# A hybrid encoder block on eight cores: four column pairs of the first own tile computed within the last prefix tile

## The diff under test

The first four of the first own tile's six pairs are computed inside the last prefix tile's program: on TensorE two before and after that tile's `front`, two around its last `state_in`; on ScalarE and VectorE between the operations of the last scan and of the output of the tile's last chunk. Their accumulators are the four buffers `x_tok`, so the wait for the last scan goes. The flag is applied to the two halos by operations of their own, each as soon as its halo is complete. In all prefix tiles the last columns of the scans are kept by VectorE, one copy for each pair of blocks, and GpSimd's conversions are regrouped.

```diff
     def xb_acc(ti, u):
-        if ti < F0:
-            return spare[i % 3][:, (u % 2) * T:(u % 2 + 1) * T]
+        if ti <= F0:
+            return (spare[i % 3] if ti < F0 else x_tok[i % 4])[:, (u % 2) * T:(u % 2 + 1) * T]
         return gen[:, 2 * (i % 4) + u % 2, :]
...
-        return ("lx_sc", ti - 1, 7) if ti == F0 else ("nm_h", 1, ti, 3)
+        return ("nm_h", 1, ti, i if ti == F0 else 3)
...
 # TensorE, last_tile
             ri(ti, 6)
             ri(ti, 7)
-
+            k, w = weights(ti, "xb", 2)
+            xb_pair(nx, 0, w)
             front(ti, 3)
+            xb_pair(nx, 1, w)
+            tally.same(("w_free", k), ("xb", nx, 10))
+
             y_off(ti, 3)
             y_diag(ti, 3)
             state_in(ti, 1)
+            k, w = weights(ti, "xb", 0)
+            xb_pair(nx, 2, w)
+            xb_pair(nx, 3, w)
...
 # ScalarE, last_tile
             lru_exps(ti, 3)
+            xb_in(nx, 0)
             lru_roots(ti, 3)
             seg_exps(ti, 3)
+            xb_in(nx, 1)
+            xb_in(nx, 2)
             y_square(ti, 3)
             y_r(ti, 3)
+            xb_out(nx, 0)
+            xb_in(nx, 3)
+            xb_out(nx, 1)
...
 # VectorE
+        def lru_keep(ti, p):
+            q = 8 + 2 * (p % 2)
+            dve.wait_ge(*on("lx_sc", ti, 2 * p + 1))
+            if MODES[ti] == "H":
+                mm = dve.do.tensor_copy(out=lru2[:, 2 * p:2 * p + 2, :], in_=gen[:, q:q + 2, T - 2:T])
+            else:
+                mm = dve.do.tensor_copy(out=lru_h[:, 2 * p:2 * p + 2].unsqueeze(2), in_=gen[:, q:q + 2, T - 1:T])
+            mm.then_inc(*up("v_lru", "lx_hc", ti, 2 * p + 1))
...
 # VectorE, last_tile (a lru_keep also behind each of the other scans of the prefix tiles)
             lru_ix(ti, 3)
+            xb_conv(nx, 0)
+            mask(ti, 3)
             lru_b(ti, 3)
             lru_scan(ti, 3)
-            mask(ti, 3)
+            lru_keep(ti, 3)
+            mix_weights(ti, 3)
             y_scale(ti, 3)
-            mix_weights(ti, 3)
+            xb_conv(nx, 1)
             y_sum(ti, 3)
             state(ti, 1)
+            xb_conv(nx, 2)
             flagged(ti)
             y_norm(ti, 3)
+            xb_conv(nx, 3)
...
 # GpSimd, prefix tiles
                     before_s(ti + 1)
-                    lru_keep(ti, 0)
                     convert(2)
-                    lru_keep(ti, 1)
                     before_l(ti + 1)
-                    convert(2)
-                    lru_keep(ti, 2)
-                    convert(2)
-                    lru_keep(ti, 3)
-                    convert(2)
+                    convert(6)
```

More of the change, by code:

```diff
@@ L246, in xb_pr @@
             return (2, 3, 0, 1, 3, 2)[i]
-        return 3 - i % 2 if ti < F0 else i % 4
+        return 3 - i % 2 if ti < F0 else i % 2 if ti == F0 else i % 4
     def xcf(ch):
@@ L490, in state_in @@
                 if MODES[ti] != "F" and s == 0:
-                    b = 6 + g
+                    b = (4 if MODES[ti] == "H" else 6) + g
                     take(b, ("st", ti, s, g), ("st_a", ti, s, g))
@@ L665, in last_tile @@
             xs_T(ti, 1, 5)
-            lx_ahead(ti, 1)
+            lx_kept(ti, 3)
+            sums(ti, 6)
             ri(ti, 4)
@@ L672, in last_tile @@
                 k, w = weights(ti, "z", h)
-                z_chunk(ti, 3, h, k, w, 6 + h)
-            sums(ti, 4)
+                z_chunk(ti, 3, h, k, w, 7 - h)
             state_in(ti, 0)
@@ L683, in last_tile @@
             state_in(ti, 1)
+            k, w = weights(ti, "xb", 0)
+            xb_pair(nx, 2, w)
+            xb_pair(nx, 3, w)
+            tally.same(("w_free", k), ("xb", nx, 2))
         def norm2_T(ti, j):
@@ L707, in own_tile @@
                 dt_in(ti, 6)
[L708 to L712, removed]
+            for h in (1,) if ti == F0 else (2, 0, 1):
                 k, w = weights(ti, "xb", h)
@@ L717, in own_tile @@
                         tally.same(("w_free", k), ("xb", ti, u0))
+            if ti == F0:
+                y_T(ti - 1, 3)
+                decays(ti, 7)
             k, w = weights(ti, "z", 0)
@@ L949, in xb_out @@
                 act.wait_ge(*on("xst", ti - 1, 3))
+            if ti == F0:
+                act.wait_ge(*on("yd", ti - 1, 3, 1))
             for u in (u0, u1):
@@ L989, in lru_gate @@
                 act.wait_ge(*on("xb_fn", ti, XB_LAST + 1))
+                if ti == F0:
+                    act.wait_ge(*on("lx_sc", ti - 1, 7))
             elif ti > 0:
@@ L1029, in gates_out @@
             if m < 4:
-                act.wait_ge(*on("nm_h", 1, ti, m))
+                act.wait_ge(*on("xb_fn", ti, XB_LAST + 1) if ti == F0 else on("nm_h", 1, ti, m))
                 if ti > F0:
@@ L1169, in last_tile @@
             xs_out(ti, 3)
-            z_out(ti, 3, 0)
-            z_out(ti, 3, 1)
             lru_exps(ti, 2)
@@ L1175, in last_tile @@
             lx_cast(ti, 3)
+            z_out(ti, 3, 0)
+            z_out(ti, 3, 1)
             lru_gates(ti, 3)
@@ L1188, in own_tile @@
                 dt_out(ti)
-            for i in range(6):
-                if i_f == 0 and i == 4:
+            for i in range(4 if i_f == 0 else 0, 6):
+                if i_f == 0 and i == 5:
                     y_T_out(ti - 1, 3)
@@ L1194, in own_tile @@
                 xb_in(ti, i)
-                if i_f == 0 and i == 1:
-                    decays_out(ti)
-                if 0 < i < 5:
+                if i_f == 0:
+                    xb_out(ti, i - 2)
+                elif 0 < i < 5:
                     xb_out(ti, i - 1)
+            if i_f == 0:
+                decays_out(ti)
             z_out(ti, 0, 0)
@@ L1470, in lru_scan @@
                                           op0=ALU.mult, op1=ALU.add).then_inc(*up("v_lru", "lx_sc", ti, ch))
+        def lru_keep(ti, p):
[6 more added lines that the diff above has]
+            mm.then_inc(*up("v_lru", "lx_hc", ti, 2 * p + 1))
+            tally.same(("lx_hc", ti, 2 * p), ("lx_hc", ti, 2 * p + 1))
         def lru_y(ti, p):
@@ L1584, in flagged, with flagged_halo @@
             dve.wait_ge(*on("lx_hc", ti, 7))
-            for out, t in ((lru_h[:], lru2[:, :, 1]), (halo_s[:, :, :], halo_s[:, :, :]), (halo_l[:, :, :], halo_l[:, :, :]), (ssm_state[:], ssm_state[:])):
+            for out, t in ((lru_h[:], lru2[:, :, 1]), (ssm_state[:], ssm_state[:])):
                 dve.do.tensor_scalar(out=out, in0=t, scalar1=flag[:, 0:1], scalar2=None, op0=ALU.mult).then_inc(*up("v_ssd", "flagged"))
             dve.wait_ge(*on("flagged"))
+        def flagged_halo(halo, event, *after):
+            dve.wait_ge(*on(*after))
+            dve.do.tensor_scalar(out=halo[:, :, :], in0=halo[:, :, :], scalar1=flag[:, 0:1], scalar2=None, op0=ALU.mult).then_inc(*up("v_in", event))
         def B_out(ti):
@@ L1600, in prefix_tile @@
             lru_scan(ti, 0)
+            lru_keep(ti, 0)
             norm_h(1, nx, 2)
@@ L1607, in prefix_tile @@
             lru_scan(ti, 1)
+            lru_keep(ti, 1)
             xb_conv(nx, 0)
@@ L1618, in prefix_tile @@
             lru_scan(ti, 2)
+            lru_keep(ti, 2)
             dt_a(nx)
@@ L1637, in last_tile @@
             xb_conv(ti, 5)
+            flagged_halo(halo_s, "flag_s", "xb_in", ti, XB_LAST)
             lru_b(ti, 0)
             lru_scan(ti, 0)
+            lru_keep(ti, 0)
             norm_h(1, nx, 2)
@@ L1646, in last_tile @@
             lru_scan(ti, 1)
+            lru_keep(ti, 1)
+            split(ti)
             for j in range(3):
@@ L1652, in last_tile @@
             state(ti, 0)
+            flagged_halo(halo_l, "flag_l", "lx_in", ti, 6)
             lru_b(ti, 2)
             lru_scan(ti, 2)
+            lru_keep(ti, 2)
             xs_decay(ti, 3)
-            split(ti)
             lru_ix(ti, 3)
+            xb_conv(nx, 0)
+            mask(ti, 3)
             lru_b(ti, 3)
             lru_scan(ti, 3)
-            mask(ti, 3)
+            lru_keep(ti, 3)
+            mix_weights(ti, 3)
             y_scale(ti, 3)
-            mix_weights(ti, 3)
+            xb_conv(nx, 1)
             y_sum(ti, 3)
             state(ti, 1)
+            xb_conv(nx, 2)
             flagged(ti)
             y_norm(ti, 3)
+            xb_conv(nx, 3)
         def own_tile(ti):
@@ L1672, in own_tile @@
                 dt_a(ti)
-            for i in range(6):
+            for i in range(4 if ti == F0 else 0, 6):
                 xb_conv(ti, i)
-                if ti == F0 and i == 0:
-                    decays(ti)
+            if ti == F0:
+                decays(ti)
+                dve.wait_ge(*on("lx_sc", ti - 1, 7))
             B_out(ti)
@@ L1831, in before_s @@
         def before_s(ti):
-            s = ("ready",) if ti == 0 else ("flagged",) if ti == F0 else ("xb_in", ti - 1, XB_LAST)
+            s = ("ready",) if ti == 0 else ("flag_s",) if ti == F0 else ("xb_in", ti - 1, XB_LAST)
             taps = [("xb_tap", ti - 1, 7, 2)] if ti > 0 else []
@@ L1836, in before_l @@
         def before_l(ti):
```

(11 more changed lines are left out.)

## The program it belongs to

```
h = rmsnorm(x);  u = h @ w_in          # columns: z | x,B,C | dt | ly | lx | gates
xbc = silu(causal_dwconv4(u_xbc))       # 12 blocks of 128 columns: x 0-7, B 8-9, C 10-11
y_a = ssd_chunked(x, dt, B, C) + d*x;  y_a = rmsnorm_groups(y_a * silu(u_z))
xc  = causal_dwconv4(u_lx)              # 8 blocks of 128 columns
r, i = sigmoid(block_diag(xc))          # a = exp(-8 r softplus(-lambda))
h_t = a_t*h_(t-1) + sqrt(1-a_t^2)*i_t*xc_t;   y_b = h * gelu(u_ly)
m = sigmoid(g_a)*(y_a @ P_a) + sigmoid(g_b)*(y_b @ P_b);  x = x + rmsnorm(m @ w_out)
x = x + rmsnorm((gelu(dwconv3(h2 @ up_gate)) * dwconv3(h2 @ up_val)) @ w_down)
```

## Baseline

| what | value |
|---|---|
| time, median of 3 | 1749.01 us (1748.31 to 1750.52) |
| the profiled execution: its own time | 1751.21 us |
| its span on the slowest core | 1749.5 us |
| busy share of the span: TensorE, VectorE, ScalarE, GpSimd | 84%, 74%, 64%, 8% |
| last stretch of the last prefix tile, 410 to 429.92 us: TensorE and VectorE busy | 6.87 us and 13.69 us of 19.92 us |
| first pairs of the first own tile, 429.92 to 454 us: the same | 16.06 us and 19.35 us of 24.08 us |
| TensorE's granted clock in these two stretches | 0.56 and 0.85 of full |

### Its profile

The page is one execution under the profiler, slowest core; times in us unless marked ns, Lnnn a source line. Parts: engine busy times, 40 slices in busy tenths (PEclk is TensorE's granted clock), DMA queues, the critical chain, the costliest instruction groups (busy, mean ns, idle before and its releaser), DMA issues.

```text
span 1749.5 us, 26979 instructions; the slowest of 8 cores (1743.6 to 1749.5 us)
## 1 busy us (share of the span) xinstructions
PE 1463.2 (84%) x8830; PEld 760.6 (43%) x8830; DVE 1300.8 (74%) x1998; ACT 1111.4 (64%) x2093; POOL 137.7 (8%) x230
## 2 busy tenths in 40 slices
PE   3665676664898989999889899998989998898997
PEld 1232333322444557744445544444454444445443
DVE  2777787866799468848995795789669668975892
ACT  2787887875599265526992653589366537963651
POOL 5031222111000100000010000000100000000000
PEclk9877687866999989999999999999999999999999
DMA  9999999999422524553225355532524651235342
GB/s 208 137 228 120 123 121 122 124 150 139 116 97 73 170 72 145 167 186 130 97 97 169 121 186 175 174 110 79 169 94 157 208 192 49 98 136 177 124 165 96
DMA packets 80525, 240.72 MB, mean 138 GB/s; under 512 B 5506, under 2 KB 51970, under 8 KB 60292
## 3 DMA queue, kind: packets, MB, share of 16 engines
q1 hardware_dynamic: 32548, 200.17, 34.4%
q0 software_dynamic: 47840, 38.83, 21.4%
HBM read 264.19 MB, written 47.19 MB: 178 GB/s over the span
## 4 chain that ended last, share of the span: by engine, by line
PE 52%; ACT 16%; issue 15%; DVE 13%; DMA 3%; POOL 1%; DVEq 0%; ACTq 0%; POOLq 0%; another core or an unknown queue 0%
PE ps_pair L362 17%; PE ps_pair L702 15%; PE ps_pair L846 8%; ACT s_gen L875 6%; DVE s_gen L1338 4%; PE ps_pair L446 3%; PE ps_pair L699 3%; DMA s_slot<-w_in 3%; ACT s_junk L875 2%; DVE s_gen L1335 2%; ACT L875 2%; DVE s_ybuf L1335 2%; DVE s_ssm_state L1335 2%; PE ps_pair L562 1%; ACT s_xcb L875 1%
## 5 line engine op out<-in xcount | busy, mean ns | idle before, releaser
L1338 DVE SCALAR_TENSOR_TENSOR s_gen<-ps_pair,s_cvec,s_gen 128x509 f32<-128x509 f32 (+2 forms) x720 | 486.3, 741 | 62.9 <-ACT s_edge L875 60.6
L362 PE MATMUL ps_pair<-s_hT,s_slot 128*128 128x512 bf16 (+1 forms) x1664 | 376.8, 384 | 18.5 <-ACT s_gen L875 9.1
L875 ACT ACTIVATE s_gen<-ps_pair,s_cvec 128x512 f32<-128x512 f32 x304 | 219.5, 774 | 151.4 <-PE ps_pair L702 73.0
L702 PE MATMUL ps_pair<-s_hT,s_slot 128*128 128x512 bf16 (+1 forms) x1296 | 258.3, 362 | 12.6 <-ACT s_hT L875 12.6
L362 PEld LDWEIGHTS ps_pair<-s_hT,s_slot 128*128 128x128 bf16 x1664 | 160.3, 99 | 220.6 <-issue 44.5
L702 PEld LDWEIGHTS ps_pair<-s_hT,s_slot 128*128 128x128 bf16 x1296 | 128.4, 100 | 140.1 <-issue 13.8
L846 PE MATMUL ps_pair<-s_slot,s_regA 128*128 128x512 bf16 x768 | 169.8, 379 | 5.5 <-DVE s_gen L1338 4.5
L362 PE MATMUL ps_pair<-s_regB,s_slot 128*128 128x512 bf16 (+2 forms) x576 | 130.8, 380 | 17.6 <-DVE s_ybuf L1338 13.4
L875 ACT ACTIVATE s_junk<-ps_pair 128x512 bf16<-128x512 f32 (+2 forms) x49 | 36.2, 739 | 170.4 <-PE ps_pair L562 89.9
L875 ACT ACT_TABLE_LOAD x91 | 116.8, 1283 | 37.3 <-DVE s_gen L1338 11.8
L875 ACT ACTIVATE s_gen<-s_gen,s_cst 128x512 f32<-128x512 f32 x192 | 136.2, 775 | 0.3
(11 more groups left out here) (199 smaller groups left out, 2050.0 us busy)
## 6 DMA issues: line engine op xcount, KB each, us to landing
s_slot<-wscr SPq DMA_DIRECT2D x150, 1024.0 KB, 7.0
s_x_tok<-x SPq DMA_DIRECT2D x36, 512.0 KB, 9.8
wscr<-w_up POOLq DMA_DIRECT2D x12, 1024.0 KB, 105.9
out<-s_x_tok SPq DMA_DIRECT2D x16, 512.0 KB, 4.1
wscr<-w_down POOLq DMA_DIRECT2D x6, 1024.0 KB, 112.5
s_gen<-x SPq DMA_DIRECT2D x12, 512.0 KB, 8.4
s_slot<-w_in POOLq DMA_DIRECT2D x4, 1024.0 KB, 40.5
wscr<-w_in POOLq DMA_DIRECT2D x4, 1024.0 KB, 65.6
```

Of the source, the lines that this page charges most:

```text
L362: mm = pe.do.matmul(out, w[:, kc, co:co + 128], act_T[:, kc, cs], start=(kc == 0), stop=(kc == 7))
L702: mm = pe.do.matmul(pair[pr][:, k, ts], w[:, kc, co:co + 128], hT[:, kc, ts], start=(kc == 0), stop=(kc == 7))
L875: return act.do.activation(out=out, in_=in_, func=func, **kw)
L1338: return dve.do.scalar_tensor_tensor(out=out, in0=a, scalar=s, in1=b, op0=op0, op1=op1)
```

## Timing with the edit

Change in run time: -1.1%.

| | before | after |
|---|---|---|
| time, median | 1749.01 us (first runs), 1750.52 us over five | 1730.54 us over five |
| ratio, 95% interval | | 0.989 [0.987, 0.9909] |
| the profiled execution: its own time, its span | 1751.21 us, 1749.5 us | 1729.46 us, 1727.9 us |
| last scan but one of the last prefix tile starts | 399.93 us | 387.98 us |
| first z columns of the first own tile start | 462.78 us | 439.07 us |

The change makes the kernel about 19 us faster. From here on, medians are over the runs in which all eight cores show a mean granted TensorE clock above 0.925 (the change then stands at 1730.0 us, 4 runs), since in the others some cores were at 0.92 or less and the kernel before took 1759 us and more.

A forecast was written before the change was run, and what follows sets the result against it. VectorE was taken to bound the kernel where the first own tile begins. From 1749 us, 10 us for the moved pairs and 6 us for VectorE's keeping gave 1733 us, range 1723 to 1745.

The forecast's parts named there:

- What bounds the transition: Where the first own tile begins: VectorE bounds the kernel, and whatever moves the z columns' start (462.78 us) moves the end.
- The two idle stretches: VectorE's waits before the last scan, 6.20 us, and ahead of pair 4, 7.44 us: 13.6 us can go, 10 counted.
- The 3.6 us: Last prefix tile: taken off the 13.6 us for low TensorE clock, products ahead of the tile's own, and interleaved evictions.
- Why pair 4 was late: First own tile: the taps of one pair take 4.03 us; TensorE stands 8.08 us until they free its banks.
- GpSimd's stall: First prefix tile: ScalarE waits for copies GpSimd makes only after conversions; on VectorE this goes, about 8 us.
- The copies' price: Prefix tiles: sixteen new small copies cost VectorE at most 3.7 us, about 2 on the path.
- the second part: Prefix tiles: keeping the scans' last columns moves from GpSimd to VectorE, net gain 6 us.
- The slower case: Last prefix tile: pairs find no gap, GpSimd's stall returns, copies' 3.7 us remain: 1753 us; chance of slower 0.06.

The follow-up runs named there:

- the keeping alone: The kernel before with VectorE keeping the prefix scans' last columns and GpSimd's conversions regrouped, no pair moved: 1740.9 us (4 runs), ratio 0.9955.
- the pairs alone: The changed kernel with the prefix scans' last columns kept by GpSimd again, the four moved pairs staying: 1737.1 us (9 runs), ratio 0.9907.

## Looking back

### Why the prediction was right, and where its steps were not

The prediction gave 1733 us, 10 us from the moved pairs and 6 us from the keeping of the scans' last columns by VectorE; the kernel takes 1730 us, and the direction and both places hold. The main cause of the measured outcome is two waits of in-order engines. With nothing but two reorderings, GpSimd's conversions put behind its copies and the last prefix tile's output transposes put behind the products of pairs 4 and 5, the old kernel took 1735.9 us, where by itself it took 1747.5 us (16 runs) and 1749.4 us (the one run beside it): 11.6 to 13.5 us of the 17.5 to 19.4 that the change gains. The change takes both waits away in its own way.

*What bounds the transition.* The prediction said that VectorE bounds the kernel where the first own tile begins, and that whatever moves the start of the z columns moves the end. That was right but for 2 us: the z columns start 23.7 us earlier, the profiled span is 21.6 us shorter, and from the first own chunk's output transposes to the end both kernels take 1235.6 us.

*The two idle stretches.* The prediction let two waits of VectorE go, 6.20 us ahead of the last scan and 7.44 us ahead of pair 4, together 13.6 us, and took off 3.6. The size was right (9.6 us measured against 10), the step was not, so the agreement is in part luck. The first stretch hardly went: 5.24 us of it are left. The first moved pair's products end on TensorE at 395.58 us, but ScalarE's program has the factors of the last scan ahead of this eviction, and so it starts only at 396.78. VectorE waits 21.3 us between the last gate product and its last convolution before and 10.2 us after (62.77 us less 41.48 busy; 51.27 less 41.12): 11.1 us less, from 7.44 that became 0.71 + 0.59, from 3.35 ahead of pair 0 and 2.12 ahead of the output's scaling that nearly vanished, from 0.96 of the 6.20, less 1.28 more at the step sizes (0.80 to 2.08). Not all of that reaches the end: the z columns, which before ran 32 products in 7.07 us, now need 4.91 us for the first 16 and wait 0.75 us. The 3.6 us were for a low TensorE clock and a later last scan. The low clock holds for the first two moved pairs (5.51 and 5.19 us) and not for the next two (3.64 and 3.63 us).

*Why pair 4 was late.* The prediction said that TensorE stood 8.08 us until the taps freed its banks, and stopped there. It did not ask whose work needed the bank. Pair 4's own banks were free since the taps of pair 0; it was the transposes, written ahead of pair 4 in TensorE's order, that needed a bank held by the taps of pair 3, which ended at 453.80 us, 0.26 us before the transposes started. With the transposes put behind pairs 4 and 5 and no pair moved, the kernel took 1740.2 us instead of 1747.5, and VectorE's 7.44 us were gone. With the transposes put back in front in the changed kernel it still took 1730.3 us, since the moved pairs sit in other banks. So moving 17 us of VectorE work into the last prefix tile is one of two ways round that wait. Beyond it, the move gives 1.4 to 1.8 us of the transition (105.7 us with the order alone, 104.3 with both, 103.9 with both and GpSimd's copies) and 3.1 us of the time (1740.2 us with the order alone, 1737.1 with the pairs moved as well and nothing kept by VectorE). Smaller moves that the change makes beside the pairs, such as the flags on the halos, are in these figures and were not taken apart.

*GpSimd's stall, "about 8 us".* The prediction had ScalarE wait for copies that GpSimd makes only behind its conversions. Right, and the mechanism is shown: with the copies still on GpSimd but ahead of the conversions, ScalarE's wait fell from 6.72 to 0.31 us and the kernel from 1747.5 to 1741.9 us. The Trainium skill says in "Perfetto Trace Analysis", section "Tensor Engine Instruction (MATMUL, LD_WEIGHTS)", that ScalarE, VectorE and GpSimd work strictly first in, first out, and TensorE can only pull weight loads ahead; the 6.72 us that ScalarE waited for a copy behind GpSimd's conversions and the 8.08 us that TensorE waited at the transposes, with pair 4 behind them, agree.

*The copies' price, "about 2" us on the path.* No such price shows. VectorE's copies take 0.17 us for four elements a partition. With the keeping by VectorE alone, the time from the first prefix scan to the last but one in the last prefix tile is 298.9 to 300.5 us on the eight cores; with GpSimd's copies ahead of the conversions it is 299.4 to 300.9 us on four cores and 303.1 to 303.6 on the other four. What those four lose lies in the two steps before the last scan but one, 21.7 and 21.2 us where the best cores take 20.0 and 19.3; with VectorE's keeping no core shows such steps, and why is open. So on the slowest cores the second part measured 10.3 us of the profile where 6 were forecast, and the copies' price is the mis-sized term. In medians the forecast fits: the keeping alone gave 6.6 us and the pairs alone 10.4.

*The slower case* was that the pairs push the last scan back as much as they save. They did not: from the last scan but one to the last, the step grew only from 14.5 to 16.1 us.

### What to carry to other kernels

When an in-order engine waits, ask which instruction at its head waits and for which buffer: what stands behind may have been ready for long, and swapping two entries can be worth as much as moving a block of work. Here two such swaps gave some 12 to 13 of 17 to 19 us. Small operations that another engine waits for do not belong behind DMA issues on the same queue. Before a difference of a few us is put down to a change, compare all eight cores: here half of them showed it and half did not.

### What the runs showed of the hardware

The moved pairs were expected to run at a low clock. They raised it: with them in the last prefix tile, TensorE was busy 19.41 of 26.90 us around its end and was granted 0.87 of its clock, where before it was busy 11.58 of 25.67 us at 0.57. Over some 26 us that begin 4 to 6 us behind the start of the last scan but one, the clock on the slowest core was 0.87 in all three profiled kernels with moved pairs and 0.57 in all five without. The window of the kernel before and those of the kernel after, with busy time by engine, the granted clock, the DMA share and GB/s:

```profile
404.25:429.92 25.67, 11.58 (x97) 6.92 (x96) 15.55 (x25) 12.67 (x22) 1.21 (x2) 0.57 1.02 118
...
394.00:420.90 26.90, 19.41 (x119) 9.45 (x118) 21.36 (x36) 13.95 (x28) 0.00 (x0) 0.87 1.09 136
420.90:439.00 18.10, 11.07 (x78) 5.70 (x79) 14.98 (x28) 11.50 (x20) 0.00 (x0) 0.89 1.07 152
439.00:461.00 22.00, 21.25 (x121) 10.83 (x121) 12.96 (x24) 15.33 (x25) 0.00 (x0) 0.94 0.40 111
```

Sixteen products of 512 columns took 5.51 and 5.19 us for the first two moved pairs, and 3.64 and 3.63 us for the next two; the rows of the last three:

```profile
404.39 5.19 PE L362 MATMUL ps_pair<-s_hT,s_slot 128*128 128x512 bf16 x16
...
411.63 3.64 PE L362 MATMUL ps_pair<-s_hT,s_slot 128*128 128x512 bf16 x16
415.78 3.63 PE L362 MATMUL ps_pair<-s_hT,s_slot 128*128 128x512 bf16 x16 [0.51 <-DVE s_x_tok L1357]
```

GpSimd can stand for 3 to 14 us between two conversions with no wait that the profile shows, while the DMA engines are busy throughout (share 1.19 from 128 to 140 us before). What it waits for there, no run here shows.
